# Attention inside a hybrid trunk: another order of scores, values and transposes over the work units

### What does this kernel compute?

```
def fox_attend(q, Fq, qpos, k, v, Fk, kpos):
    s = jnp.einsum('bqhd,bkhd->bhqk', q, k).astype(F32) * HEAD_DIM ** -0.5
    s = s + Fq.transpose(0, 2, 1)[..., :, None] - Fk.transpose(0, 2, 1)[..., None, :]
    s = jnp.where(kpos[None, None, None, :] <= qpos[None, None, :, None], s, -jnp.inf)
    p = jax.nn.softmax(s, axis=-1)
    return jnp.einsum('bhqk,bkhd->bqhd', p.astype(v.dtype), v)
```

### What was edited?

Three orders are rewritten, and `sample_scores(w)` becomes `sample_scores(w, k)`, which makes one of the three parts (k = 0, 1, 2) at a call, each with the wait that it had. No instruction is added or removed; the instructions of all engines number the same before and after.

- On TensorE a step of the loop was `transposes(w)`, `scores(w + 2)`, `values(w)`. It is now `scores(w + 2)`, `values(w - 1)`, `transposes(w)`. The six parts of the sample's scores stand between the values and transposes of units 5 to 7, where before each sample unit's scores stood in one piece, unit 9's behind `begin_b(0)`.
- On ScalarE a step was `output(w - 1)`, `exps(w + 1)`, `keys_first(w)`; it is now `keys_first(w)`, `exps(w + 2)`, `output(w)`. `decay_exp(0)` moves behind `exps(9)` and `keys_first(8)`.
- On VectorE the loop is the same but for its end: `normalise(7)` moves ahead of `negative_max(8)`, and `negative_max(9)` moves ahead of `decay_arguments(0)` and `begin_operands(0)`, `normalise(9)` ahead of `begin_operands(0)`.

```diff
--- before.py
+++ after.py
@@ -814,15 +814,16 @@
                 norm_mixer_c_end(x)
 
             exps(0)
-            for w in range(LONG):
-                if w:
-                    output(w - 1)
-                exps(w + 1)
+            exps(1)
+            for w in range(LONG - 1):
                 keys_first(w)
+                exps(w + 2)
+                output(w)
+            keys_first(LONG - 1)
             output(LONG - 1)
-            decay_exp(0)
             exps(LONG + 1)
             keys_first(LONG)
+            decay_exp(0)
             output(LONG)
             keys_first(LONG + 1)
             token_copies(0)
@@ -1217,16 +1218,18 @@
 
             negative_max(0)
             negative_max(1)
-            for w in range(LONG - 1):
+            for w in range(LONG - 2):
                 normalise(w)
                 negative_max(w + 2)
+            normalise(LONG - 2)
             normalise(LONG - 1)
+            negative_max(LONG)
             normalise(LONG)
+            negative_max(LONG + 1)
             decay_arguments(0)
+            normalise(LONG + 1)
             begin_operands(0)
-            negative_max(LONG + 1)
             first_b(0)
-            normalise(LONG + 1)
             products(0)
             first_c(0)
             for p in range(NT + 1):
@@ -1586,29 +1589,30 @@
                     mm(ps[:, b + e, 0:nk], sel_f[r, 2 * (w % 2) + e], Fp[r, 0:nk], start=False, stop=True,
                        skip_group_check=True).then_inc(S["s_done"], 1)
 
-            def sample_scores(w):
+            def sample_scores(w, k):
 
                 c0, _, n = unit_cols(w)
                 pair = w % 2
                 b = 3 * pair
-                pe.wait_ge(S["s_exp"], 2 * LONG - 2 if pair == 0 else 2 * LONG)
-                for k, keys, f in ((0, kcT[:, pair, 0:512], Fs[:, 0:512]), (1, kcT[:, pair, 512:PAST], Fs[:, 512:PAST]),
-                                   (2, hb[:, DK + pair, SCOL:SCOL + TS], Fs[:, PAST:])):
-                    if pair and k:
-                        pe.wait_ge(S["o_act"], LONG - 2 + k)
-                    elif k == 2:
-                        pe.wait_ge(S["s_exp"], 2 * LONG)
-                    nk = keys.shape[1]
-                    for e in range(2):
-                        r = HALVES[e]
-                        mm(ps[r, b + k, 0:nk], hb[r, DQ + pair, c0:c0 + n], keys[r], start=True, stop=False,
-                           skip_group_check=True)
-                    for e in range(2):
-                        r = HALVES[e]
-                        last = mm(ps[r, b + k, 0:nk], sel_f[r, 2 * pair + e, 0:n], f[r], start=False, stop=True,
-                                  skip_group_check=True)
-                        if k:
-                            last.then_inc(S[("s_part", "s_done")[k - 1]], 1)
+                if pair and k:
+                    pe.wait_ge(S["o_act"], LONG - 2 + k)
+                elif pair or k == 2:
+                    pe.wait_ge(S["s_exp"], 2 * LONG)
+                else:
+                    pe.wait_ge(S["s_exp"], 2 * LONG - 2)
+                keys, f = ((kcT[:, pair, 0:512], Fs[:, 0:512]), (kcT[:, pair, 512:PAST], Fs[:, 512:PAST]),
+                           (hb[:, DK + pair, SCOL:SCOL + TS], Fs[:, PAST:]))[k]
+                nk = keys.shape[1]
+                for e in range(2):
+                    r = HALVES[e]
+                    mm(ps[r, b + k, 0:nk], hb[r, DQ + pair, c0:c0 + n], keys[r], start=True, stop=False,
+                       skip_group_check=True)
+                for e in range(2):
+                    r = HALVES[e]
+                    last = mm(ps[r, b + k, 0:nk], sel_f[r, 2 * pair + e, 0:n], f[r], start=False, stop=True,
+                              skip_group_check=True)
+                    if k:
+                        last.then_inc(S[("s_part", "s_done")[k - 1]], 1)
 
             def transposes(w):
 
@@ -1970,21 +1974,27 @@
                 last.then_inc(S["vt_pe"], 1)
             pe.wait_ge(S["vt_act"], NT)
             for w in range(LONG - 2):
+                scores(w + 2)
+                if w:
+                    values(w - 1)
                 transposes(w)
-                scores(w + 2)
-                values(w)
             pe.wait_ge(S["ld_cache"], 32)
+            sample_scores(LONG, 0)
+            sample_scores(LONG, 1)
+            values(LONG - 3)
             transposes(LONG - 2)
-            sample_scores(LONG)
+            sample_scores(LONG, 2)
+            sample_scores(LONG + 1, 0)
             values(LONG - 2)
             transposes(LONG - 1)
+            sample_scores(LONG + 1, 1)
+            values(LONG - 1)
+            sample_scores(LONG + 1, 2)
             decay_rows(0)
-            values(LONG - 1)
+            transposes(LONG)
             begin_b(0)
-            sample_scores(LONG + 1)
-            transposes(LONG)
+            values(LONG)
             begin_c_products(0)
-            values(LONG)
             transposes(LONG + 1)
             join_middle(0, 0, 0)
             begin_c_tokens(0)
```

### What did one profiled run look like?

How to read it: one execution, slowest core, us unless ns; L and a number is a source line. 1 busy time by engine, 2 the same in 40 slices (tenths; PEclk the granted TensorE clock), 3 DMA queues, 4 the chain that set the end, 5 groups by cost and what they waited for, 6 DMA issues and landing times.

```text
span 787.3 us, 12953 instructions
## 1 busy us (share of the span) xinstructions
PE 673.3 (86%) x5464; PEld 451.2 (57%) x5464; DVE 355.0 (45%) x618; ACT 193.7 (25%) x372; POOL 90.4 (11%) x122
## 2 busy tenths in 40 slices
PE   3999999899997768889878589999999999999700
PEld 2777776677775436788877234557445444444200
DVE  0407999346277344566665314544411211121158
ACT  0303110664452332223323502211101111111031
POOL 1000000000001004445450000000201101100050
PEclk9999999899998698999999689996899999999955
DMA  9212112111104000100063100019499999997473
GB/s 317 69 51 84 55 53 57 52 54 54 54 1 167 1 1 2 57 3 5 4 220 126 49 1 27 27 53 388 128 347 363 368 366 378 370 367 272 135 241 120
DMA packets 29654, 107.94 MB, mean 137 GB/s; under 512 B 8976, under 2 KB 12176, under 8 KB 25248
## 3 DMA queue, kind: packets, MB, share of 16 engines
q1 hardware_dynamic: 18136, 79.18, 28.7%
q10 hardware_dynamic: 7848, 14.86, 5.1%
q0 software_dynamic: 3616, 13.11, 4.6%
HBM read 92.49 MB, written 14.65 MB: 136 GB/s over the span
## 4 chain that ended last, share of the span: by engine, by line
PE 71%; DVE 19%; issue 3%; DMA 3%; ACT 2%; POOL 0%; DVEq 0%; POOLq 0%; SPq 0%; ACTq 0%
PE ps L1566 16%; PE ps L2132 14%; PE ps L1936 7%; PE ps L2142 7%; DVE r_unit L967 7%; PE ps L1786 2%; PE ps L1772 2%; DVE r_unit L983 2%; PE ps L2110 2%; DMA r_x<-in_xT 1%; PE ps L1907 1%; PE ps L1809 1%; PE ps L1956 1%; PE ps L1582 1%; PE ps L1622 1%
## 5 line engine op out<-in xcount | busy, mean ns | idle before, releaser
L1566 PE MATMUL ps<-r_x 128*128 128x288 f32 x800 | 201.6, 414 | 13.1 <-DMA r_x<-in_xT 13.1
L1566 PEld LDWEIGHTS ps<-r_x 128*128 128x128 f32 x800 | 154.8, 194 | 58.0 <-issue 14.6
L2132 PE MATMUL ps<-r_unit,mix 128*128 128x512 f32 x256 | 112.5, 592 | 0.0
L2132 PEld LDWEIGHTS ps<-r_unit,mix 128*128 128x128 f32 x256 | 47.4, 190 | 53.6 <-issue 53.6
L2142 PE MATMUL ps<-r_unit,mix 128*128 128x512 f32 x128 | 57.6, 593 | 0.9 <-DVE mix L1422 0.9
L1427 DVE TENSOR_TENSOR mix<-r_proj,ps 128x256 f32<-128x256 f32 x16 | 6.7, 420 | 104.6 <-ACT r_proj L885 104.6
L967 DVE SCALAR_TENSOR_TENSOR r_unit<-r_unit,par 128x606 f32<-128x606 f32 x60 | 51.0, 850 | 2.1
L566 POOL DMA_INDIRECT r_unit<-x_rows,block_tokens x16 | 16.0, 1002 | 256.5 <-PE ps L2110 128.2
L700 ACT COPY r_proj<-ps 128x288 f32<-128x288 f32 x25 | 10.0, 399 | 131.4 <-PE ps L1566 131.4
L2142 PEld LDWEIGHTS ps<-r_unit,mix 128*128 128x128 f32 x128 | 24.2, 190 | 31.3 <-issue 30.1
L1936 PE MATMUL ps<-r_gdn,mix 128*128 128x512 f32 x64 | 31.5, 629 | 8.0 <-DVE mix L1216 8.0
(11 more groups left out here) (367 smaller groups left out, 982.0 us busy)
## 6 DMA issues: line engine op xcount, KB each, us to landing
r_unit<-in_w_gu SPq DMA_DIRECT2D x16, 2048.0 KB, 9.7
r_unit<-in_w_dn SPq DMA_DIRECT2D x16, 1024.0 KB, 10.9
r_x<-in_w_in SPq DMA_DIRECT2D x25, 512.0 KB, 3.5
slots_y<-mix ACTq DMA_DIRECT2D x16, 512.0 KB, 9.5
r_x<-in_xT SPq DMA_DIRECT2D x2, 1152.0 KB, 13.2
r_gdn<-in_w_out SPq DMA_DIRECT2D x4, 512.0 KB, 5.6
r_proj<-in_x_tok SPq DMA_DIRECT2D x4, 512.0 KB, 5.2
r_proj<-in_w_out SPq DMA_DIRECT2D x4, 512.0 KB, 6.7
```

The costliest lines, as they stand in the source:

```text
L1566: last = mm(ps[:, 2 * (j % 2) + h, 0:HALF], wring[j % RING][:, k], xT[:, k, h * HALF:(h + 1) * HALF], start=(k == 0), stop=(k == KD - 1))
L2132: last = mm(ps[:, 2 + x], xbT[x][:, k], wgu[x][:, k], start=(k == 0), stop=(k == KD - 1))
```

### How long did it take before?

| | |
|---|---|
| runs | 791.08, 784.62, 791.16 us; median 791.08 |
| the profiled execution | 789.23 us, its span 787.3 us |
| busy, share of the span | TensorE 86%, VectorE 45%, ScalarE 25%, GpSimd 11% |
| mean granted clock of TensorE | 0.922 of full speed |
| chain that ended last | TensorE 71%, VectorE 19%, issue 3%, DMA 3%, ScalarE 2% |

### What did the forecast say?

A chain of waits between TensorE and VectorE was taken to bound the stretch. Start 250.7, work 39.0, waits 1.1 + 2.6 and low clock 2.0 gave 295.4, 22.2 us less: 767.0, predicted as 768 us, range 761 to 779.

### Faster or slower?

The edit saved 2.9% of the run time.

The changed kernel takes 765.56 us (median of 4 runs, 765.13 to 768.16) where the kernel before takes 790.57 (median of 4, 784.62 to 791.16): a ratio of 0.9707, with a 95% interval from 0.9655 to 0.9759. It is 25 us faster; forecast were 768 us and a range from 761 to 779. The ratios in this text are taken over all the runs of two kernels, not from their medians alone, and so differ a little from what the medians give (here 0.9684).

The account below looks back on a forecast made before the run.

Parts of the forecast that it names:

- The ring: Prompt loop: TensorE and VectorE wait by turns; 14.5 us idle falls to 2 or less, 512-key step 7.1 to 3.5.
- The work: Attention stretch: TensorE's products, none added or removed, would take 39.0 us if all ran at 2.4 GHz.
- The waits left over: TensorE's remaining waits in the stretch: 1.1 us in the loop's first turns and 2.6 us at the end.
- The clock: Attention stretch: low clock costs 12.2 us before, 2.0 us after, a gain of 10.2 us.
- the start: `scores(2)` begins at 250.7, 0.6 us earlier; TensorE's pause of over a microsecond before it may lower the clock.
- The rest: Everything behind the first `join_sum`: the gain passes to the end in full, give or take up to 2 us.
- The sum: First `join_sum`: start 250.7, work 39.0, waits 1.1 + 2.6, low clock 2.0, end at 295.4; 22.2 us less.
- the clock staying as it was: Rival for the attention stretch: 12.2 us of low clock remain, time 777 us; chance 0.12.
- the slower case: Rival: the clock stays down through the whole stretch, all 39.0 us of work cost double, 804 us; chance 0.02.
- The new wait on ScalarE: Rival: `exps(w + 2)`, queued behind `keys_first(w)`, makes TensorE wait a microsecond in six turns, 775 us; chance 0.10.
- the two signs of being wrong: Forecast wrong if clock is low for over 5 us of work, or what follows the first `join_sum` takes longer.
- The rival of the experiments by which the clock had no part of its own: Kernel before with pauses filled: the clock's part is small, the gain is standing; 789 to 796 us; no chance given.

Follow-up runs that it names:

- `e7_after_again`: The changed kernel run once more, with no edit, beside two variants of its start pause on one chip: 765.16 us.
- the filled pauses: The kernel before with one unread 128x512 product ahead of each prompt unit's transposes, order unchanged: 780.50 us, ratio 0.9862.
- `e4_values_last`: The changed kernel, but in TensorE's loop each unit's values follow its own transposes, not put off a step: 770.25 us, ratio 0.9755.
- `e5_start_pause`: The changed kernel, but the scores of unit 2 also wait for unit 1's exponentials, so TensorE's start pause is longer: 767.23 us.

### Why was the prediction right?

Point by point, by its own steps.

- **The ring.** Right. The waits of 14.5 us are 0.3, the turn of 7.12 us is 3.53 (3.5 forecast), and the first `join_sum` stands at 293.6 (295.4). In the whole stretch TensorE's idle time went from 15.08 to 2.67 us. Undone alone, with the end kept, it gives back most of the gain: 61.73 us of stretch against 44.48.
- **The work.** 39.0 us forecast, 40.15 measured at a clock of 1.00. I had halved all busy time of the low stretches; the two units of 384 keys already said 2.91 to 1.55, a ratio of 1.88, and by that 24.35 / 1.88 + 26.82 is 39.8. This is the term that was mis-sized.
- **The waits left over.** 3.7 us forecast, 2.67 measured. In the loop 1.1 against 0.3: the small units' turns are covered better than I estimated. At the end 2.6 against 1.19 + 0.61 + 0.39 + 0.19 = 2.4, at the places named (`products(0)`, `output(7)`, `keys_first(8)`), and 0.6 at `begin_c_products` (L1747), which I hadn't named.
- **The clock.** 2.0 us of low clock forecast, none in the first profile, one stretch of it in the second (`e7_after_again`), as the text had said of the start. The share of the clock in the gain, 10.2 us forecast, is 11.0 by TensorE's busy time (51.18 to 40.15) and 8.9 by the filled pauses, which still held one low stretch. Both parts were needed: neither 12 us of standing nor 9 us of clock alone makes 24.
- **The rest.** Passed on in full: 469.9 us behind the first `join_sum`, 469.7 before.
- **The sum.** 295.4 forecast, 293.58 measured: 0.1 for the start, 1.2 for the work, -1.0 for the waits, -2.0 for the clock. These errors are of both signs and in part cancel, so that the end came within 1.8 us is in part luck; none of the terms is off by more than 2 us, and that isn't.

The rivals: the clock staying as it was did not come in either profile of the changed kernel, though `e4_values_last` with nearly its order had it low for some 10 us; nor did the slower case. The new wait on ScalarE did not come in the loop. Of the two signs of being wrong, a clock low for more than 5 us of work did not come (none in the first profile, some 3.5 us in the second). The other, a longer time behind the first `join_sum`, came by the letter: 469.9 us, and 471.5 in the second profile, against 469.7. The profiles of all kernels spread from 468.1 to 472.5 there, so no cost can be read from it. The rival of the experiments by which the clock had no part of its own fell with the run of the filled pauses.

### What carries over to other kernels?

Where two engines hand a chain of work to and fro, look at what each waits for besides the other: here the scores needed only a free bank and had been queued behind transposes that needed fresh data. Put the work whose operands are long ready into the pause, and put off by a step what needs the other engine's last copy; both edits had to be made (4 us were lost with one of them undone). Count TensorE's pauses twice, once as standing and once as the clock that they bring down: a table of busy time and granted clock by stretches gives an estimate of both before anything is run (with the ratio measured between the two levels, 1.88 here, and not with 2), and a product that nobody reads, in the pause, tells them apart.

### What was not expected of the hardware?

- More work for TensorE made a kernel faster: 8 products of 128x512 added in its pauses, 780.50 us against 788.29.
- Behind the same pause, 1.25 us, the clock fell in some executions and not in others: 1.00 throughout in the first profile of the changed kernel, 3 us at 1.2 GHz in the second, some 10 in `e4_values_last`. After it fell, it stayed down for over 6 us under work without a break (`e5_start_pause`, 249.74 to after 256). What decides that was not tried.
- The clock fell elsewhere without any pause. In the projection of the kernel before, TensorE is busy for 26.60 of the 26.60 us from 24.0 to 50.6, the last of it partly with 30 products of 12x12 (46.2 to 49.4 us), and the granted clock of the next 3.4 us is 0.56. In `e4_values_last` the same work is followed by a clock of 1.00. So idle time is not the only thing that goes ahead of a fall, and no run here shows what else does. The two stretches, of before:

```profile
24.00:50.60 26.60, 26.60 (x128) 21.31 (x128) 8.89 (x12) 5.13 (x13) 0.00 (x0) 0.99 0.23 78
50.60:54.00 3.40, 3.40 (x9) 2.40 (x9) 0.00 (x0) 0.00 (x0) 0.00 (x0) 0.56 0.00 0
```

- An execution's time moves with the start of this stretch, 247.4 to 252.3 us in the profiles here, and that too goes with the clock. From 24 to 100 us its mean is 1.00 in the profiles whose projection's last product starts at 241.8, 0.96 where it starts at 243.4 to 243.9, and 0.93 where it starts at 245.5 to 246.6. What comes behind the first `join_sum` takes 468.1 to 472.5 us.
